# Nine value rows of a feed-forward layer with split weights, whose low halves GpSimd makes

## The chip, the cores and the metric

The program runs on the 8 NeuronCores of one Trainium2 chip at the same time. Each core does its own share of the tokens with the whole set of weights; the cores do not talk to each other. The metric is the device time in microseconds (us) of the slowest core. The kernel before takes 301.32 us, the median of 3 runs (301.13 to 301.7).

The engines of a core are TensorE (PE in the profile; PEld is its weight load), VectorE (DVE), ScalarE (ACT), GpSimd (POOL) and SyncE (SP), which here only starts transfers.

## What is computed

One layer of an encoder on 1024 + 64 tokens of width 1024, all in float32: a gated MLP branch and a windowed attention branch, mixed and added to the input, and then a convolutional feed-forward layer. Only the last is touched:

```python
up = h2 @ w_up                    # h2 = RMSNorm(x) * gain, w_up: 1024 x 5632
a, val = split(up, 2)             # two halves of 2816 columns
c = b_conv + sum(w_conv[i] * a_shifted[i] for i in range(3))
x = x + (gelu(c) * val) @ w_down  # w_down: 2816 x 1024
y = RMSNorm_final(x)
```

## The kernel before, in words

**Units.** Features lie on the 128 partitions and a core's 142 tokens along the free axis. The work is a list of units (`UNITS`); one unit makes 128 output features, from 8 weight tiles of 128x128, into one PSUM bank. The feed-forward layer has 22 tiles of 128 features (`FT`), and the list goes `a 0, val 0, a 1, val 1, ..., a 21, val 21`: an `a` unit makes a gate row, a `val` unit a value row. Then come the down products (`d`). Each engine has a loop of its own over the same list, and its order is fixed by the program; semaphores join them.

**Whole and split units.** TensorE takes a float32 product in one of two ways. A *whole* unit (`whole_product`, L1141) multiplies the float32 weights as they came by the float32 tokens: 8 matmuls, two records each in the profile (L1152). A *split* unit (`product`, L1123) has the weights as a high half in the engine's rounded float32 form (`w_hi`) and a low half in bfloat16 (`w_lo`, the weight less its high half): 8 matmuls of the high half against the high and low halves of the tokens, 284 columns (L1132), and 8 of the low half against the tokens in bfloat16, 142 columns (L1137). `whole(kind, m)` (L114) says which units are whole. Of the value rows these are the even ones, 0 to 3 and 21; of the gate rows 0 to 3 and 21. So from `a 4` on there are three split units and then one whole, over and over.

**Who makes the halves.** The weights of a unit (a slot of 128x1024 float32, 512 KB) come by DMA into a ring of 12 (`RAW`). For a split slot ScalarE makes the high half by a copy (`weight_high`, L547, record L551), five slots ahead of its unit (`AHEAD_HI`), and VectorE the low half by a subtraction (`weight_low`, L758, record L763), three ahead (`AHEAD_LO`). Both have rings of 6 places (`RING`). `slots_ahead(n, ahead)` (L381) lists the split slots that become due at unit n. TensorE waits for a low half by `low_done(n)` (L372): the count of the one semaphore `w_lo_done`. SyncE starts the load of slot n (`load_weights`, L405) when slot n - 12 is done with: for a split slot that is `low_done`, for a whole one the end of its product.

**After the product.** The results of a split unit lie in two regions of the bank. ScalarE copies the low region to `tmp` (`low_region`, L553, record L560), and VectorE adds the two (`total`, L769, record L777). A whole value row from row 2 on is copied out by ScalarE alone (`whole_out`, L562, record L575). For each tile VectorE and ScalarE also do the convolution (L641, L945, L968), the gelu (L646), the gating product (`gated`, L984) and the halves of its result (L653, L654, L988). GpSimd copies the ends of each gate row (`keep_tail`, L495, record L499) once VectorE's step L968 has been done; VectorE waits for that copy before it writes the gate row two tiles on.

Of the kernel before, what the change touches and what calls it, by code (L numbers as in the profile page):

```python
# [23 lines left out]
F32 = mybir.dt.float32  # L24
F32R = mybir.dt.float32r
BF16 = mybir.dt.bfloat16
ALU = mybir.AluOpType
# [13 lines left out]
FT = FF // P  # L41
# [30 lines left out]
UNIT = {u: n for n, u in enumerate(UNITS)}  # L72
# [9 lines left out]
SLOTS_OF, SLOT_COLS, FREED = [], [], []  # L82
# [28 lines left out]
BEFORE_GATES = SLOTS_OF[UNIT["d", 1]][1]  # L111


def whole(kind, m):  # L114

    return {"u": m < 6, "gb": m % 3 == 0, "ga": m % 3 == 1, "pa": m == 0, "pb": m in (0, 1, 4, 7), "o": m < 3 or m == 5,
            "a": m < 4 or m > 20, "val": m % 2 == 0 or m < 4 or m > 20}.get(kind, False)

# [5 lines left out]
SPLIT = [n for unit, mine in enumerate(SLOTS_OF) for n in mine if not WHOLE[unit] and (unit == 0 or mine != SLOTS_OF[unit - 1])]  # L126
# [2 lines left out]
BY_TMP = [not WHOLE[n] and UNITS[n][0] not in ("o", "d") for n in range(len(UNITS))]  # L129
REGIONS = [sum(BY_TMP[i] for i in range(EARLY, n)) for n in range(len(UNITS))]  # L130
PARTIAL_OF = {n: i + 1 for i, n in enumerate(n for n in range(EARLY, len(UNITS)) if not WHOLE[n] and not BY_TMP[n])}
RAW = 12
RING = 6
RING_EXACT = 5
# [62 lines left out]
def program(nc, xt, xact, wall, cols, rows, ws1, ws2, tabs, cache_kt, cache_v, y_out, k_out, v_out, vn_out, conv_out):  # L197
    with ExitStack() as ctx:
        def sem(name):
            return ctx.enter_context(nc.semaphore(name))  # L200
# [121 lines left out]
        x_in = sems("x_in", KT // 2)  # L322
        w_in = sems("w_in", RAW)
        col_in, row_in, tab_in, ws_in, cache_in, xa_in = (sem(n) for n in ("col_in", "row_in", "tab_in", "ws_in", "cache_in", "xa_in"))
        w_hi_done, w_lo_done = sem("w_hi_done"), sem("w_lo_done")
        unit_done, part_done = sem("unit_done"), sem("part_done")
        evacuated = sems("evacuated", BANKS)
        tmp_ready, partial = sem("tmp_ready"), sem("partial")
# [42 lines left out]

        def low_done(n):  # L372

            return w_lo_done, PLACE[n] + 1

        def given_back(n):

# [3 lines left out]
        def slots_ahead(n, ahead):  # L381

            begin = SLOTS_OF[n - 1][-1] + 1 + ahead if n > EARLY else EXACT
            return [c for c in range(begin, min(SLOTS_OF[n][-1] + 1 + ahead, NSLOTS)) if c in PLACE]

        def raw(n):
            return w[:, n % RAW, 0:SLOT_COLS[n]]

# [4 lines left out]
        def high_part(n):  # L393
            return w_hi[:, PLACE[n] % RING, 0:SLOT_COLS[n]]

        def low_part(n):
            if n < EXACT:
                return w_lo_exact[:, PLACE[n] % RING_EXACT, 0:SLOT_COLS[n]]
            return w_lo[:, PLACE[n] % RING, 0:SLOT_COLS[n]]
# [36 lines left out]
        @block.gpsimd  # L436
        def _(pool):
            def factor(n, dst, src):

                pool.wait_ge(mcol_ready, n + 1)  # L440
                pool.tensor_tensor(dst[:], src[:], half_neg[:].broadcast_to([P, src.shape[-1]]), ALU.pow).then_inc(factors, 1)

            def new_keys_values():
                for t in (1, 2):
                    pool.wait_ge(*out_of(UNIT["v", t]))
                pool.dma_start(v_out[0:P], v[:, 1, :]).then_inc(stored, 16)
                pool.dma_start(v_out[P:P + DEC], v[0:DEC, 2, :]).then_inc(stored, 16)
                for b in range(2):
                    pool.wait_ge(*out_of(UNIT["k", b]))
                for h in range(2):  # L450
                    pool.dma_start(k_out[:, h].rearrange("j d t -> d j t"), kz[64 * h:64 * h + 64, :, AC:H4C]).then_inc(stored, 16)

            def penalties():

                pool.wait_ge(tab_in, 16)
                pool.wait_ge(col_in, 16)
                for j in range(NX):
                    pool.tensor_scalar(xbias[:, j, :], xdist, column("x_slope", j), 1.0, ALU.mult, ALU.mult).then_inc(biases, 1)

            def penalty(i):  # L460
                if i >= DEEP:

                    pool.wait_ge(max_step, i - DEEP + 1)
                slope = 2.0 ** (-8.0 * (head_of(*divmod(i, 2)) + 1) / HEADS)
                pool.tensor_scalar(bias[:, i % DEEP, :], dist, -slope * HD ** 0.5, 1.0, ALU.mult, ALU.mult).then_inc(biases, 1)

            def sinks(s):

                pool.wait_ge(sinks_negative, 1)
                if s >= SC_DEEP:  # L470
                    pool.wait_ge(turned, s - SC_DEEP + 1)
                if s < PAIRS:
                    both = sc[:, s % SC_DEEP, :].rearrange("p (h t) -> p h t", h=2)[:, :, 2 * P]
                    first = head_of(s, 0)
                    last = pool.tensor_copy(both, row[:, ROW_SINK + first:ROW_SINK + first + 5:4])
                else:
                    last = pool.tensor_copy(sc[:, s % SC_DEEP, XKEYS:XKEYS + 1], column("x_sink", s - PAIRS))
                last.then_inc(sinks_in, 1)

            def gated_values(h):  # L480

                pool.wait_ge(u_gelu, h + 1)
                pool.wait_ge(s_ready, 2 * h + 2)
                pool.tensor_tensor(a_op[:, 4 * h:4 * h + 4, :], u[:, 4 * h:4 * h + 4, :], s[:, 4 * h:4 * h + 4, :], ALU.mult)\
                    .then_inc(source["a"], 4)

            def gate_the_values(h):

                pool.wait_ge(sig_ready, 1 + h)
                for n in range(4 * h, 4 * h + 4):  # L490
                    pool.wait_ge(*out_of(UNIT["pa", n]))
                pool.tensor_tensor(pa[:, 4 * h:4 * h + 4, :], pa[:, 4 * h:4 * h + 4, :], gate_a[:, 4 * h:4 * h + 4, :], ALU.mult)\
                    .then_inc(gated_a, 1)

            def keep_tail(f):  # L495

                pool.wait_ge(row_step, f + 1)
                ends = a_row[:, f % 2, HB_AT - HALO:].rearrange("p (c t) -> p c t", c=2)[:, :, 0:HALO]
                pool.tensor_copy(tails[:, f], ends).then_inc(tail_kept, 1)  # L499

            def final_gain(n):
                pool.wait_ge(x2_ready, n + 1)
                pool.wait_ge(sq3_ready, n + 1)
                pool.tensor_scalar(x2[:, n, 0:NG], x2[:, n, 0:NG], column("fin_g", n), 1.0, ALU.mult, ALU.mult).then_inc(x2g_ready, 1)

            pool.wait_ge(zeroed, 5)
            factor(0, rcol, mcol)
            new_keys_values()
            penalties()
            for n in range(EARLY, len(UNITS)):  # L510
                kind, m = UNITS[n]
                if kind == "u" and m % 4 == 0:
                    t = m // 4
                    pool.wait_ge(ln_var, t + 1)
                    pool.tensor_tensor(lrstd[:, t:t + 1], lrstd[:, t:t + 1], half_neg[:], ALU.pow).then_inc(ln_factor, 1)
                step = step_at(n)
                if step is not None:
                    if step < PAIRS:
                        penalty(2 * step)
                        penalty(2 * step + 1)  # L520
                    sinks(step)
                if (kind, m) == ("q", 0):

                    pool.wait_ge(unit_done, EARLY)
                    pool.wait_ge(vn_ready, 2)
                    pool.dma_start(vn_out, gv[64:P, 1, :]).then_inc(stored, 16)
                if (kind, m) == ("q", KT - 1):
                    gated_values(0)
                    gated_values(1)
                if (kind, m) in (("pa", 6), ("pb", 0)):  # L530
                    gate_the_values(int(kind == "pb"))
                if (kind, m) == ("a", 0):
                    factor(1, rcol2, mcol2)
                if kind == "a":
                    keep_tail(m)
                if (kind, m) == ("d", 0):
                    pool.wait_ge(tail_kept, FT)

                    pool.dma_start(conv_out, tails[:]).then_inc(stored, 16)
                if kind == "d":  # L540
                    final_gain(m)
            factor(2, rcol2, mcol2)
            pool.wait_ge(stored, 6 * 16)
# [183 lines left out]
        def _(dve):  # L727
# [30 lines left out]
            def weight_low(n):  # L758

                dve.wait_ge(w_hi_done, PLACE[n] + 1)  # L760
                if n < EXACT and PLACE[n] >= RING_EXACT:
                    dve.wait_ge(*given_back(SPLIT[PLACE[n] - RING_EXACT]))
                dve.tensor_tensor(low_part(n), raw(n), high_part(n).bitcast(F32), ALU.subtract).then_inc(w_lo_done, 1)  # L763
# [226 lines left out]
            for n in range(EARLY, len(UNITS)):  # L990
                kind, m = UNITS[n]
                for c in slots_ahead(n, AHEAD_LO):
                    if c != BEFORE_GATES:
                        weight_low(c)
                if not (WHOLE[n] and kind in BY_ACT):
                    if kind in ("u", "gb", "ga", "pa"):
# [456 lines left out]
```

## Time and profile before

| | |
|---|---|
| median of 3 runs | 301.32 us |
| the profiled execution | 302.61 us, its span on the slowest core 300.8 us |
| TensorE matmuls busy | 280.5 us, 93% |
| VectorE busy | 227.3 us, 76% |
| ScalarE busy | 187.6 us, 62% |
| GpSimd busy | 44.6 us, 15% |
| DMA | 77.29 MB, mean 257 GB/s |

The span runs from the first to the last instruction. The busy time of an engine is the time in which at least one of its instructions ran. One instruction's duration is longer than its share of a row of them, since the next one starts before it has ended; what an engine needs for a row of work is read from start to start. The stage of the feed-forward rows with split weights lies between about 187 and 258 us of the span, the down products between about 253 and 290.

### The profile page before, as it was taken

How to read it: one execution, taken by the hardware profiler on the slowest of the kernel's cores; microseconds unless marked ns; L12 is line 12 of the kernel's file. 1: busy time of each engine (PE TensorE's matmuls, PEld its weight loads, DVE VectorE, ACT ScalarE, POOL GpSimd, SP SyncE). 2: the span in 40 equal slices, each digit the busy share in tenths (PEclk: the TensorE clock that was granted, in tenths of full speed). 3: DMA queues.
4: the chain of work that ended last, by engine and by line, in shares of the span. 5: the costliest groups of instructions: out<-in, count | busy, mean ns of one | idle time of the engine just before them, and what ended most of it. 6: DMA issues, size and time to landing. Idle time of an engine off the chain costs nothing.

```text
span 300.8 us, 6563 instructions; the slowest of 8 cores (297.9 to 300.8 us)
## 1 busy us (share of the span) xinstructions
PE 280.5 (93%) x2418; PEld 262.0 (87%) x2418; DVE 227.3 (76%) x534; ACT 187.6 (62%) x386; POOL 44.6 (15%) x77
## 2 busy tenths in 40 slices
PE   0799999999999999999999999999999999999960
PEld 0599888999988888888999999999999999899950
DVE  1686488879787786856788837888999979999920
ACT  3677064567357688666948106988888877787300
POOL 0000251013085140001200000100000001031320
PEclk9999999999999999999999999999999999999995
DMA  7999999999988777789679989999999999996006
GB/s 169 318 335 295 259 351 326 298 314 328 336 275 232 211 192 205 208 212 257 195 248 300 310 249 271 273 295 306 305 290 332 315 276 297 294 308 214 2 0 76
DMA packets 23631, 77.29 MB, mean 257 GB/s; under 512 B 3568, under 2 KB 5008, under 8 KB 23472
## 3 DMA queue, kind: packets, MB, share of 16 engines
q1 hardware_dynamic: 22768, 75.89, 83.9%
q10 hardware_dynamic: 544, 0.29, 0.9%
q0 software_dynamic: 288, 0.70, 0.6%
q8 instruction: 19, 0.31, 0.5%
q14 instruction: 12, 0.10, 0.1%
HBM read 75.59 MB, written 1.27 MB: 256 GB/s over the span
## 4 chain that ended last, share of the span: by engine, by line
PE 88%; DVE 4%; DMA 2%; ACT 1%; issue 1%; POOL 0%; SPq 0%; DVEq 0%; ACTq 0%; POOLq 0%
PE ps L1152 23%; PE ps L1132 21%; PE ps L1116 10%; PE ps L1137 10%; PE ps L1181 7%; PE ps L1097 4%; PE ps L1184 3%; DMA x<-xt 2%; PE ps L1280 2%; PE ps L1239 2%; DVE w_lo L763 1%; PE ps L1262 1%; PE ps L1165 1%; PE ps L1222 1%; PE ps L1199 1%
## 5 line engine op out<-in xcount | busy, mean ns | idle before, releaser
L551 ACT ACTIVATE w_hi<-w 128x1024 fp32r<-128x1024 f32 (+1 forms) x96 | 98.3, 1032 | 22.4 <-DMA w<-wall 17.1
L763 DVE TENSOR_TENSOR w_lo<-w,w_hi 128x1024 bf16<-128x1024 f32 (+1 forms) x84 | 101.5, 1223 | 1.0 <-ACT w_hi L551 0.3
L1132 PE MATMUL ps<-hl,w_hi 128*128 128x284 f32 x480 | 77.9, 304 | 0.0
L1132 PEld LDWEIGHTS ps<-hl,w_hi 128*128 128x128 f32 x480 | 65.3, 189 | 2.8 <-issue 2.7
L1137 PE MATMUL ps<-b,w_lo 128*128 128x142 bf16 x480 | 40.9, 226 | 0.0
L1152 PE MATMUL ps<-a_op,w 128*128 128x142 f32 x256 | 33.5, 286 | 0.1
L1137 PEld LDWEIGHTS ps<-b,w_lo 128*128 128x128 bf16 x480 | 29.7, 98 | 4.0
L560 ACT ACTIVATE tmp<-ps 128x142 f32<-128x142 f32 x56 | 15.9, 285 | 26.5 <-PE ps L1137 26.4
L1152 PEld LDWEIGHTS ps<-a_op,w 128*128 128x128 f32 x256 | 31.7, 190 | 0.4 <-issue 0.4
L1152 PE MATMUL ps<-xn,w 128*128 128x142 f32 x224 | 29.2, 286 | 0.0
L1181 PE MATMUL ps<-ghl,w_hi 128*128 128x280 f32 x176 | 28.5, 303 | 0.6 <-DVE w_lo L763 0.6
L1152 PEld LDWEIGHTS ps<-xn,w 128*128 128x128 f32 x224 | 27.8, 189 | 0.9 <-issue 0.8
L1181 PEld LDWEIGHTS ps<-ghl,w_hi 128*128 128x128 f32 x176 | 23.7, 189 | 0.7 <-DVE w_lo L763 0.7
L1116 PE MATMUL ps<-w_hi,xg_hi 128*128 128x512 f32 (+1 forms) x56 | 19.5, 347 | 0.0
L1116 PE MATMUL ps<-w_lo_exact,xg_hi 128*128 128x512 f32 (+1 forms) x56 | 19.3, 344 | 0.0
L1116 PE MATMUL ps<-w_hi,xg_lo 128*128 128x512 f32 (+1 forms) x56 | 19.2, 344 | 0.0
L945 DVE SCALAR_TENSOR_TENSOR cv<-a_row,col,cv 128x140 f32<-128x140 f32 x44 | 15.6, 355 | 1.0 <-ACT cv L641 0.8
L641 ACT ACTIVATE cv<-a_row,col 128x140 f32<-128x140 f32 x22 | 10.9, 496 | 8.6 <-DVE a_row L968 8.5
L1097 PE MATMUL ps<-xg_hi,w_hi 128*128 128x384 f32 x16 | 7.4, 465 | 9.2 <-ACT xg_hi L589 9.2
L763 DVE TENSOR_TENSOR w_lo_exact<-w,w_hi 128x1024 fp32r<-128x1024 f32 x12 | 14.6, 1242 | 1.7 <-ACT w_hi L551 1.6
L499 POOL COPY tails<-a_row 128x4 f32<-128x4 f32 x22 | 5.6, 255 | 66.9 <-DVE a_row L968 66.9
L1184 PE MATMUL ps<-gb,w_lo 128*128 128x140 bf16 x176 | 15.0, 225 | 0.0
(150 smaller groups left out, 403.0 us busy)
## 6 DMA issues: line engine op xcount, KB each, us to landing
w<-wall SPq DMA_DIRECT2D x128, 512.0 KB, 8.3
w<-wall SPq DMA_DIRECT2D x8, 384.0 KB, 8.7
row<-rows SPq DMA_DIRECT2D x1, 1600.0 KB, 24.1
x<-xt SPq DMA_DIRECT2D x4, 384.0 KB, 8.8
xa<-xa SPq DMA_DIRECT2D x1, 568.0 KB, 13.7
w<-ws SPq DMA_DIRECT2D x1, 512.0 KB, 23.8
tab<-tabs SPq DMA_DIRECT2D x1, 384.0 KB, 11.0
y<-u_merged_x SPq DMA_DIRECT2D x2, 140.0 KB, 5.1
```

The source lines that it names most:

```text
L551: act.activation(high_part(n), raw(n), ACT.Copy).then_inc(w_hi_done, 1)
L560: act.activation(tmp[:, i % 3, :], bank(n)[:, NA:2 * NA], ACT.Copy).then_inc(tmp_ready, 1)
L641: act.activation(cv[:, f % DEEP], a_row[:, f % 2, 0:NG], ACT.Identity, bias=column("conv_b", f), scale=column("conv_w", f))\
L763: dve.tensor_tensor(low_part(n), raw(n), high_part(n).bitcast(F32), ALU.subtract).then_inc(w_lo_done, 1)
L945: dve.scalar_tensor_tensor(c, a[:, i:NG + i], column("conv_w", i * FT + f), c, ALU.mult, ALU.add).then_inc(conv_step, 1)
L1097: last = pe.matmul(bank(n)[:, 0:TOK], a(slot)[:, P * k:P * k + P], b[:, k, :], start=(i, k) == (0, 0), stop=(i, k) == (2, KT - 1), skip_gr ...
L1116: last = pe.matmul(bank(first + t)[:, 0:width], b[:, k, at:at + P], a(slot)[:, width * (k % per):][:, 0:width], start=k == 0 and i == 0, s ...
L1132: pe.matmul(bank(n)[:, 0:2 * NA], high_part(slot)[:, P * k:P * k + P], hl[:, k].rearrange("p h t -> p (h t)"), start=k == 0, stop=k == KT ...
L1137: last = pe.matmul(bank(n)[:, 0:NA], low_part(slot)[:, P * k:P * k + P], b[:, k, :], start=False, stop=k == KT - 1, skip_group_check=True)
L1152: last = pe.matmul(bank(n)[:, 0:NA], raw(slot)[:, P * k:P * k + P], src[:, k, :], start=k == 0, stop=k == KT - 1)
L1181: pe.matmul(bank(n)[:, 0:2 * NG], high_part(slot)[:, P * (k - k0):P * (k - k0) + P], ghl[:, k].rearrange("p h t -> p (h t)"), start=k == 0 ...
L1184: last = pe.matmul(bank(n)[:, 0:NG], low_part(slot)[:, P * (k - k0):P * (k - k0) + P], gb16[:, k, :], start=False, stop=k == FT - 1, skip_ ...
```

## The change

The value rows 4, 6, ..., 20 are split and no longer whole. Their low halves are made by GpSimd, in front of its other work for the unit four ahead of the one that needs them, with a semaphore of their own (`w_lo_by_pool`). VectorE's loop leaves these slots out, and `low_done` gives the one semaphore or the other. By the lists as they were, ScalarE makes the nine high halves and the `tmp` copies, VectorE the nine totals, and the slots of these rows are given back with the low half.

```diff
-            "a": m < 4 or m > 20, "val": m % 2 == 0 or m < 4 or m > 20}.get(kind, False)
+            "a": m < 4 or m > 20, "val": m < 4 or m > 20}.get(kind, False)
...
+LOW_BY_POOL = [("val", m) for m in range(4, FT - 1, 2)]
+BY_POOL = [n for n in SPLIT if n in [SLOTS_OF[UNIT[u]][0] for u in LOW_BY_POOL]]
+BY_DVE = [n for n in SPLIT if n not in BY_POOL]
+AHEAD_POOL = 4
...
         def low_done(n):
-            return w_lo_done, PLACE[n] + 1
+            return (w_lo_by_pool, BY_POOL.index(n) + 1) if n in BY_POOL else (w_lo_done, BY_DVE.index(n) + 1)
...
+            def weight_low(n):
+                pool.wait_ge(w_hi_done, PLACE[n] + 1)
+                pool.tensor_tensor(low_part(n), raw(n), high_part(n).bitcast(F32), ALU.subtract).then_inc(w_lo_by_pool, 1)
...
             for n in range(EARLY, len(UNITS)):
                 kind, m = UNITS[n]
+                for c in slots_ahead(n, AHEAD_POOL):
+                    if c in BY_POOL:
+                        weight_low(c)
...
                 for c in slots_ahead(n, AHEAD_LO):
-                    if c != BEFORE_GATES:
+                    if c != BEFORE_GATES and c not in BY_POOL:
                         weight_low(c)
```

## Rows read from the trace of the kernel before

**Rows 1.** Chain of waits: start us, us, engine, tile, line, count.
```profile
226.73 1.99 PE ps L1152 x16
...
230.29 1.09 PE ps L1132 x8
231.38 0.52 PE ps L1137 x8
...
233.52 1.99 PE ps L1152 x16
...
257.30 0.88 DVE w_lo L763
258.23 1.30 PE ps L1181 x8
```
**Rows 2.** Stretch: us, busy PE, PEld, DVE, ACT, POOL, clock, DMA share, GB/s.
```profile
187.20:258.20 71.00, 70.48 (x658) 68.44 (x656) 64.78 (x166) 60.53 (x156) 5.81 (x21) 1.00 0.97 296
```
**Rows 3.** Timeline, VectorE in one cycle: start us, us, engine, line, operation, out<-in.
```profile
226.54 0.29 DVE L777 TENSOR_TENSOR vv<-ps,tmp 128x140 f32<-128x140 f32 x1
226.75 1.21 DVE L763 TENSOR_TENSOR w_lo<-w,w_hi 128x1024 bf16<-128x1024 f32 x1
227.89 0.30 DVE L777 TENSOR_TENSOR a_row<-ps,tmp 128x142 f32<-128x142 f32 x1
...
228.37 0.22 DVE L968 SCALAR_TENSOR_TENSOR a_row<-a_row,col 128x4 f32<-128x4 f32 x1
...
229.21 1.22 DVE L763 TENSOR_TENSOR w_lo<-w,w_hi 128x1024 bf16<-128x1024 f32 x1
230.75 0.31 DVE L777 TENSOR_TENSOR a_row<-ps,tmp 128x142 f32<-128x142 f32 x1 [0.32 <-ACT tmp L560]
```
**Rows 4.** Waits, 191 to 258 us: who waited for whom, us, times, longest.
```profile
DVE a_row L777 <- ACT tmp L560: 5.1, 9, 1.3
```
**Rows 5.** Timeline, ScalarE in the same cycle.
```profile
231.14 1.05 ACT L551 ACTIVATE w_hi<-w 128x1024 fp32r<-128x1024 f32 x1
232.09 0.28 ACT L560 ACTIVATE tmp<-ps 128x142 f32<-128x142 f32 x1
...
233.55 0.29 ACT L560 ACTIVATE tmp<-ps 128x142 f32<-128x142 f32 x1 [0.80 <-PE ps L1137]
```
**Rows 6.** Timeline, GpSimd in the same cycle.
```profile
228.65 0.26 POOL L499 COPY tails<-a_row 128x4 f32<-128x4 f32 x1 [3.55 <-DVE a_row L968]
```
**Rows 7.** Timeline, GpSimd and VectorE at 141 us.
```profile
141.65 1.41 POOL L492 TENSOR_TENSOR s_pa<-s_pa,gate_a 128x568 f32<-128x568 f32 x1 [13.76 <-ACT gate_a L633]
142.72 0.30 DVE L777 TENSOR_TENSOR s_pa<-ps,tmp 128x142 f32<-128x142 f32 x1 [2.26 <-ACT tmp L560]
```
**Rows 8.** Timeline, GpSimd and VectorE at 84 us.
```profile
84.59 3.77 POOL L484 TENSOR_TENSOR a_op<-u_merged_x,s_pa 128x568 f32<-128x568 f32 x2
...
84.84 2.25 DVE L763 TENSOR_TENSOR w_lo<-w,w_hi 128x1024 bf16<-128x1024 f32 x1
```
**Rows 9.** Timeline, GpSimd and VectorE at 148 us.
```profile
147.76 0.74 DVE L755 TENSOR_TENSOR hl<-o_x,hl 128x568 fp32r<-128x568 f32 x1
148.01 1.74 POOL L492 TENSOR_TENSOR s_pa<-s_pa,gate_a 128x568 f32<-128x568 f32 x1 [4.95 <-DVE s_pa L777]
148.42 2.42 DVE L763 TENSOR_TENSOR w_lo<-w,w_hi 128x1024 bf16<-128x1024 f32 x1
```
**Rows 10.** Timeline, VectorE early in the feed-forward stage.
```profile
190.53 0.36 DVE L945 SCALAR_TENSOR_TENSOR cv<-a_row,col,cv 128x140 f32<-128x140 f32 x1 [0.80 <-ACT cv L641]
```
**Rows 11.** Timeline, GpSimd and VectorE at 264 us.
```profile
263.87 2.36 DVE L763 TENSOR_TENSOR w_lo<-w,w_hi 128x1024 bf16<-128x1024 f32 x2
264.48 1.92 POOL L504 TENSOR_SCALAR u_merged_x<-u_merged_x,col 128x140 f32<-128x140 f32 x1 [11.32 <-ACT sq L664]
```
**Rows 12.** Stretches at the end of the span, as rows 2.
```profile
290.00:292.00 2.00, 0.85 (x8) 0.80 (x8) 0.16 (x1) 0.00 (x0) 1.04 (x2) 1.00 0.00 0
292.00:294.00 2.00, 0.17 (x3) 0.07 (x1) 1.51 (x4) 0.00 (x0) 0.00 (x0) 0.73 0.17 49
```

More of the change, by code:

```diff
@@ L324, in program @@
         col_in, row_in, tab_in, ws_in, cache_in, xa_in = (sem(n) for n in ("col_in", "row_in", "tab_in", "ws_in", "cache_in", "xa_in"))
-        w_hi_done, w_lo_done = sem("w_hi_done"), sem("w_lo_done")
+        w_hi_done, w_lo_done, w_lo_by_pool = sem("w_hi_done"), sem("w_lo_done"), sem("w_lo_by_pool")
         unit_done, part_done = sem("unit_done"), sem("part_done")
```

## The prediction

> **What bounds the kernel now.** I read the chain of waits first. Through the feed-forward rows it runs along TensorE's matmuls back to back: a split unit is 1.09 + 0.52 = 1.61 us, a whole one 1.99, and from one whole value row to the next, two feed-forward tiles, it is 6.79 us (226.73 to 233.52). At the stage's end it leaves TensorE: VectorE's low half of 257.30 is what the product of 258.23 waited for [rows 1]. The busy times of the stage, 187.20 to 258.20, say how little stands behind TensorE's 70.48 of 71.0 us: VectorE has 64.78, ScalarE 60.53, GpSimd 5.81 [rows 2]. VectorE's timeline gives its need for the two tiles, start to start [rows 3]: a 128x1024 low half 1.14 (226.75 to 227.89), three of them 3.42; the small operations of one `a` tile 1.32 (227.89 to 229.21), twice 2.64; the total of a split value row 0.21 (226.54 to 226.75). Sum 6.27 us of 6.79. What is left is mostly waiting for ScalarE's copies, 0.32 at 230.75 and 5.1 us over the stage [rows 4]. ScalarE has 0.80 idle in such a cycle, and a high half costs it 0.95 (231.14 to 232.09) [rows 5].
>
> **The change, part by part.**
>
> TensorE: nine value rows (m = 4, 6, ..., 20) go from whole to split, 9 x (1.99 - 1.61) = 3.4 us less. Its cycle becomes 4 x 1.61 = 6.44.
>
> ScalarE: nine more high halves of 0.95. The copy of the low region takes the place of the copy of the whole row, of the same size, at nothing. Its cycle becomes 6.79 - 0.80 + 0.95 = 6.94, or some 0.3 less where it has slack that doesn't show as a wait. That alone is above TensorE's 6.44; VectorE's new cycle, below, is longer and hides it.
>
> VectorE: nine more totals, 9 x 0.21 = 1.9 us. Its own low halves stay as many as they were.
>
> GpSimd: nine subtractions of 128x1024 with two inputs in SBUF. It has the time: here it does a copy of 0.26 us per tile [rows 6]. The kernel before has no such instruction on it; the nearest is a 128x568 multiplication with two inputs. One alone, at 141.65, took 1.41 us [rows 7]. Of two at 84.59, 3.77 together, the second could run once VectorE's low half was over (84.84 + 2.25 = 87.09) and ended at 88.36: 1.27 us [rows 8]. By proportion 1024 elements are 2.29 (from 1.27) or 2.54 (from 1.41); if 0.2 of the 1.27 were fixed, 2.13. I take 2.25, nearest to the row with VectorE at work beside it, and keep 2.13 and 2.54 as ends. (GPSIMD Engine Reference, section 3.1, of the Trainium skill measures 4497 ns for a two-input addition of 2048 elements; an estimate from it is 2.25 for 1024, and by it the sum would be the same.)
>
> Where this collides: GpSimd and VectorE do not run side by side when both read two SBUF operands. The low half at 84.84 took 2.25 where the one at 229.21 took 1.22; it began 0.25 after GpSimd's multiplication [rows 3, 8]. At 148.01 it is plainer: GpSimd's multiplication lasts to 149.75, and the low half begun at 148.42 took 2.42, so it ended 1.09 after GpSimd, about its bare length; GpSimd itself took 1.74 and not 1.41, since VectorE's subtraction from 147.76 to 148.50 came first [rows 9]. One stops for the other's whole instruction. Not stopped is an operation that reads PSUM and one SBUF tile: 0.30 at 142.72, inside GpSimd's multiplication [rows 7]. In the feed-forward cycle every operation of VectorE but the totals reads two SBUF tiles, so each of the nine subtractions is taken out of VectorE's time.
>
> Where it falls: GpSimd's subtraction for value row m + 2 stands behind its copy of tile m's tail, which starts at 228.65 where VectorE's step for it is at 228.37 [rows 3, 6]. VectorE then has 0.7 us of small operations and a low half ahead of it, all on two SBUF tiles: no idle time of its own lies under the hold. The exception is the first subtraction, early in the stage, where VectorE stood idle 0.80 before 190.53 [rows 10]; the hold covers that.
>
> The wait that is added: a value row's matmuls wait for GpSimd, and behind them stands all of TensorE. GpSimd gets its turn at 228.9, 2.2 us after the value row of 226.73 begins, and the next one is due 6.44 after that: its 2.25, and 1.14 more if one low half goes first, fit in. GpSimd's next tail copy now stands behind the subtraction; VectorE asks for it two tiles later. The weight queue waits, for these nine slots, for GpSimd's subtraction and not for the end of the product, which is earlier: no cost. High halves keep a ring of six places that now turns in six units and not in eight; ScalarE's two units of lead over VectorE remain.
>
> So VectorE becomes the bound: 6.27 + 0.21 + 2.25 = 8.73 us a cycle against TensorE's 6.44. The sum over the stage is VectorE's: +1.9 (totals) + 9 x 2.25 = 20.3 (holds) - 5.1 (its waits for ScalarE's copies, gone since TensorE is now ahead of it) - 0.8 (under the first hold) - 0.9 (in about half of the holds a 0.21 total runs under it) = **+15.4 us**. TensorE's 3.4 us are not taken off: they become waiting. Behind 258.23 nothing changes, as the down products are TensorE's, and the chain enters them through VectorE already.
>
> The rule against a row: SBUF — State Buffer, section "SBUF: two separate sides", of the Trainium skill says that whichever of the two starts first gets the shared pair for the whole instruction. The row at 264.48 is not quite so: GpSimd's 128x140 multiplication began during the first of two low halves (263.87, 2.36 together) and was over at 266.40, so it let the second pass [rows 11]. If GpSimd gets in behind the small operations, as by the rule, no total runs under a hold: +16.3. If it gets in behind a low half, as in the row, a total often comes next: +14.4. The 0.9 above stands between.
>
> The profiled execution took 302.61 us, 1.8 more than its span of 300.8 and 1.3 more than the median of the runs shown, 301.32. The changed kernel: 302.61 + 15.4 = 318.0 in a profiled execution, **316.7 us timed**.
>
> **The rivals.**
>
> *Only the large operations stop.* No row shows a 140-element operation of VectorE stopped by GpSimd. If these pass, a hold costs what is left of it when VectorE comes to its low half, about 0.6 later: 9 x 0.6 = 5.4 less, 311. Against it: they read two SBUF tiles as the large ones do.
>
> *The two run side by side*, and the kernel is faster. Then VectorE needs 6.48 a cycle, TensorE 6.44, and ScalarE 6.6 to 6.9 is the bound: against 6.79 between 0.2 less and 0.1 more, over nine cycles 299.5 to 302.2, likeliest 300.3. It decides where a subtraction costs VectorE under some 0.3 us. Rows 8 and 9 speak against it.
>
> *GpSimd is let in too late.* If VectorE's stream passes it over again and again, as one low half did at 264.48, TensorE stops at the value row, VectorE runs dry behind its lead of three units, and GpSimd's 2.25 and a restart (a unit of 1.61, a copy of 0.29) lie open: some 2 us more a cycle, 18 in all, 335. Against it: totals and waits break VectorE's stream in every cycle.
>
> *TensorE's clock falls.* TensorE will wait 2.3 us in a cycle. The granted clock is 1.00 over 290 to 292, where it was busy 0.85 of 2.0 us, and 0.73 over the next 2.0, where it was busy 0.17 [rows 12]. At half speed a cycle is 12.9; over three cycles that is 3 x 4.2 = 12.6 more, 329. Against it: no single wait is longer than a hold.
>
> **How the numbers follow.** The forecast has 0.70, with a range of its own: holds of 2.13 to 2.54 are -1.1 to +2.6; all totals or none under them -1.0 to +0.9; a handover of 0 to 0.15 at each, 0 to +1.4; old waits that stay, 0 to +2: about 313 to 322. Large operations only 0.14, side by side 0.05, too late 0.07, clock 0.04. The range reaches from 308 to 324: it takes in the first rival and leaves out about 0.18. A measurement of this kernel can tell some 0.2% (0.6 us) from no change: faster 0.04, within it 0.02, slower 0.94.
>
> **What would show it.** In each feed-forward cycle after, one VectorE operation on two SBUF tiles is about 2.2 us longer and lies inside a GpSimd subtraction; VectorE is busy nearly all of the stretch; TensorE has 3.4 us less of matmuls there and waits 15 to 19 us in all for VectorE's low halves; ScalarE's idle time grows. It would be wrong if GpSimd's subtractions ran beside low halves of 1.22, if TensorE waited for GpSimd's low half rather than VectorE's, if the granted clock fell below 1.00 between 190 and 270, or if a cycle took 6.5 to 6.8 us.

## The result and the profile after

The changed kernel takes 318.45 us (median of 4 runs, 317.98 to 318.99) against 301.51 for the kernel before in the same comparison. The ratio is 1.055, 95% interval 1.053 to 1.057: 16.9 us slower, where 15.4 slower (316.7 us, range 313 to 322) was forecast. In some executions part of the cores show a lower granted clock and the time is several per cent longer; the times and ratios here leave those executions out. The profiled execution took 317.98 us with a span of 315.8, so 2.2 lie around the span and not 1.8.

The engines' busy times and two groups of the page of the changed kernel:

```profile
PE 284.4 (90%) x2418; PEld 263.9 (84%) x2418; DVE 245.8 (78%) x543; ACT 196.4 (62%) x395; POOL 67.1 (21%) x86
...
L514 POOL TENSOR_TENSOR w_lo<-w,w_hi 128x1024 bf16<-128x1024 f32 x9 | 22.8, 2532 | 0.1
L1001 DVE TENSOR_TENSOR ghl<-gsrc,ghl 128x140 fp32r<-128x140 f32 x22 | 19.5, 893 | 0.0
```

GpSimd's nine subtractions take 2.5 us in the mean: eight take 2.4 to 2.5, and the first, which begins during one of VectorE's low halves, 3.25. The second group is the odd one: an operation of 140 elements, which takes 0.30 where nothing is beside it, has a mean of 0.89.

The feed-forward stretch of the changed kernel, in the columns of [rows 2], and its waits:

```profile
187.00:273.00 86.00, 74.25 (x649) 69.92 (x648) 81.95 (x170) 67.89 (x163) 28.21 (x30) 0.92 0.84 244
```
```profile
ACT cv L654 <- DVE a_row L981: 12.2, 13, 2.3
PE ps L1145 <- DVE w_lo L776: 11.8, 8, 2.3
...
DVE a_row L790 <- ACT tmp L573: 2.0, 2, 1.4
```

Before, TensorE was busy 70.48 of 71.0 us there and VectorE 64.78 [rows 2]. Now VectorE is busy 81.95 of 86, TensorE waits 11.8 us for VectorE's low halves, ScalarE waits for VectorE's gate rows, and VectorE's own wait for ScalarE's copies is down from 5.1 [rows 4] to 2.0 us.

One cycle in the timeline of the changed kernel shows where VectorE's time goes:

```profile
221.13 0.30 DVE L997 TENSOR_TENSOR gsrc<-vv,cv 128x140 f32<-128x140 f32 x1
221.22 2.45 POOL L514 TENSOR_TENSOR w_lo<-w,w_hi 128x1024 bf16<-128x1024 f32 x1
...
221.35 2.48 DVE L1001 TENSOR_TENSOR ghl<-gsrc,ghl 128x140 fp32r<-128x140 f32 x1
...
223.75 1.21 DVE L776 TENSOR_TENSOR w_lo<-w,w_hi 128x1024 bf16<-128x1024 f32 x1
...
225.02 1.31 PE L1145 MATMUL ps<-hl,w_hi 128*128 128x284 f32 x8 [1.99 <-DVE w_lo L776]
...
229.88 2.46 POOL L514 TENSOR_TENSOR w_lo<-w,w_hi 128x1024 bf16<-128x1024 f32 x1
```

GpSimd starts while VectorE's gating product runs, which keeps its 0.30, and the next operation, 140 elements on two SBUF tiles, takes 2.48 instead of 0.30. The low half behind it comes 2.2 us late, and TensorE stands 1.99 us for it. From one subtraction to the next it is 229.88 - 221.22 = 8.66 us, where two tiles took 6.79 before [rows 1].

The copies of the tiles' ends on GpSimd make good marks, as there is one for each tile. Changed kernel, tiles 2, 6, 18 and 21:

```profile
186.98 0.26 POOL L504 COPY tails<-a_row 128x4 f32<-128x4 f32 x1 [3.26 <-DVE a_row L981]
...
203.52 0.26 POOL L504 COPY tails<-a_row 128x4 f32<-128x4 f32 x1 [3.55 <-DVE a_row L981]
...
255.68 0.26 POOL L504 COPY tails<-a_row 128x4 f32<-128x4 f32 x1 [3.55 <-DVE a_row L981]
...
267.60 0.26 POOL L504 COPY tails<-a_row 128x4 f32<-128x4 f32 x1 [3.78 <-DVE a_row L981]
```

The kernel before, the same tiles:

```profile
188.05 0.26 POOL L499 COPY tails<-a_row 128x4 f32<-128x4 f32 x1 [3.26 <-DVE a_row L968]
...
201.40 0.26 POOL L499 COPY tails<-a_row 128x4 f32<-128x4 f32 x1 [3.55 <-DVE a_row L968]
...
242.12 0.26 POOL L499 COPY tails<-a_row 128x4 f32<-128x4 f32 x1 [3.55 <-DVE a_row L968]
...
251.95 0.26 POOL L499 COPY tails<-a_row 128x4 f32<-128x4 f32 x1 [3.34 <-DVE a_row L968]
```

From tile 2 to tile 21 it is 80.62 us after and 63.90 before: 16.7 more, nearly the whole of the loss. Of it 3.2 come up to tile 6 (16.54 against 13.35), 11.4 in the six cycles between tiles 6 and 18 (52.16 against 40.72), and 2.1 after. From here on this length from tile 2 to tile 21 is called the stage. In the kernel before it is 63.90 to 63.92 on all eight cores, where the whole spans differ by up to 2.9, as cores reach tile 2 at different times. In the changed kernel it is 79.87 to 79.92 on four cores and 80.62 to 80.67 on the other four, the one shown among them; the part on TensorE's clock says why.

### The profile page after: what moved, and what is told of

Read it like the earlier page. It is cut to its first block, busy times and chain, and to the rows that moved or that the text cites. A ratio compares the mean times of both kernels' runs of the same rounds, so it can differ in the third digit from the quotient of the medians.

```text
span 315.8 us, 6599 instructions; the slowest of 8 cores (314.1 to 315.8 us)
## 1 busy us (share of the span) xinstructions
PE 284.4 (90%) x2418; PEld 263.9 (84%) x2418; DVE 245.8 (78%) x543; ACT 196.4 (62%) x395; POOL 67.1 (21%) x86
## 4 chain that ended last, share of the span: by engine, by line
PE 66%; DVE 20%; issue 5%; ACT 3%; DMA 2%; POOL 0%; SPq 0%; DVEq 0%; ACTq 0%; POOLq 0%
PE ps L1165 15%; PE ps L1145 14%; PE ps L1129 10%; DVE w_lo L776 8%; PE ps L1194 7%; PE ps L1150 6%; PE ps L1110 4%; DVE ghl L1001 4%; PE ps L1197 3%; DVE cv L958 2%; DVE gsrc L997 2%; DMA x<-xt 2%; PE ps L1293 2%; PE ps L1252 2%; PE ps L1275 1%
## 5 line engine op out<-in xcount | busy, mean ns | idle before, releaser
L564 ACT ACTIVATE w_hi<-w 128x1024 fp32r<-128x1024 f32 (+1 forms) x105 | 107.6, 1033 | 22.0 <-DMA w<-wall 16.8
L776 DVE TENSOR_TENSOR w_lo<-w,w_hi 128x1024 bf16<-128x1024 f32 (+1 forms) x84 | 103.8, 1250 | 1.0 <-ACT w_hi L564 0.3
L1145 PE MATMUL ps<-hl,w_hi 128*128 128x284 f32 x552 | 93.9, 314 | 11.8 <-DVE w_lo L776 11.8
L1145 PEld LDWEIGHTS ps<-hl,w_hi 128*128 128x128 f32 x552 | 78.9, 198 | 16.1 <-DVE w_lo L776 13.3
L1150 PE MATMUL ps<-b,w_lo 128*128 128x142 bf16 x552 | 49.3, 233 | 0.0
L1150 PEld LDWEIGHTS ps<-b,w_lo 128*128 128x128 bf16 x552 | 36.1, 101 | 4.9 <-issue 0.2
L573 ACT ACTIVATE tmp<-ps 128x142 f32<-128x142 f32 x65 | 18.4, 283 | 24.4 <-PE ps L1150 24.3
L514 POOL TENSOR_TENSOR w_lo<-w,w_hi 128x1024 bf16<-128x1024 f32 x9 | 22.8, 2532 | 0.1
L1001 DVE TENSOR_TENSOR ghl<-gsrc,ghl 128x140 fp32r<-128x140 f32 x22 | 19.5, 893 | 0.0
L446 POOL TENSOR_TENSOR rcol<-mcol,half_neg 128x2 f32<-128x2 f32 (+1 forms) x3 | 3.5, 1155 | 60.0 <-DVE mcol L758 60.0
```

The lines of the kernel that those rows point to most:

```text
L514: pool.tensor_tensor(low_part(n), raw(n), high_part(n).bitcast(F32), ALU.subtract).then_inc(w_lo_by_pool, 1)
L564: act.activation(high_part(n), raw(n), ACT.Copy).then_inc(w_hi_done, 1)
L573: act.activation(tmp[:, i % 3, :], bank(n)[:, NA:2 * NA], ACT.Copy).then_inc(tmp_ready, 1)
L1001: dve.tensor_tensor(ghl[:, f, 1, :], gsrc[:, f % DEEP, :], ghl[:, f, 0, :].bitcast(F32), ALU.subtract).then_inc(g_lo, 1)
L1145: pe.matmul(bank(n)[:, 0:2 * NA], high_part(slot)[:, P * k:P * k + P], hl[:, k].rearrange("p h t -> p (h t)"), start=k == 0, stop=k == KT ...
L1150: last = pe.matmul(bank(n)[:, 0:NA], low_part(slot)[:, P * k:P * k + P], b[:, k, :], start=False, stop=k == KT - 1, skip_group_check=True)
```

## The experiments

**Theories.** *Stop*: a GpSimd instruction that reads SBUF stops VectorE's operations on two SBUF tiles for its own length, and VectorE, with little time to spare, becomes the bound. Rivals: *split* (the cost is in splitting the rows: totals, high halves, rings of six) and *late* (TensorE waits for GpSimd's semaphore).

The stage of each kernel, the median over its eight cores, read as above:

| kernel | GpSimd beside VectorE, each of nine | stage, us | time against before |
|---|---|---|---|
| before | nothing | 63.91 | 1 |
| no_input | constant to 1024 elements, 0.95 us | 63.91 | 1.000 (0.998 to 1.003) |
| one_input | one input of 1024, 1.11 us | 65.41 | 302.9 in one run |
| two_inputs | two inputs of 1024, 2.5 us | 77.58 | 1.046 (1.041 to 1.050) |
| low_by_vector | nothing; nine rows split | 71.29 | 1.025 (1.021 to 1.028) |
| narrow | two inputs of 128, 0.53 us; nine rows split | 65.05 | 1.004 (1.003 to 1.006) |
| changed kernel | two inputs of 1024, 2.45 us; nine rows split | 80.27 | 1.055 (1.053 to 1.057) |
| filled | the same, TensorE's waits filled | 79.91 | 1.054 (1.052 to 1.056) |
| three_rows | nothing; three rows split | 63.84 | 1.000 (0.999 to 1.001) |

**GpSimd's work without the split.** Put into the kernel before, behind the copy of tiles 2, 4, ..., 18:

```diff
+            def extra():
...
+                pool.tensor_tensor(spare, row[:, ROW_G:ROW_G + D], row[:, ROW_B:ROW_B + D], ALU.subtract).then_inc(extra_done, 1)
...
+                if kind == "val" and m % 2 == 0 and 2 <= m <= 18:
+                    extra()
```

> The kernel before, all its rows whole as they were, plus nine GpSimd subtractions of 128x1024 float32 (two SBUF inputs, into a tile that nobody reads any more) at the places where the changed kernel makes the low halves. If such an instruction stops VectorE's two-input operations for its whole length: 9 x 2.25 = 20.3, less 5.1 of VectorE's waits and 0.8 under the first one, +14.4 us, about 316. If the cost of the change lies in the split of the rows (totals, high halves, rings): no change, 301.5. If it lies in TensorE's wait for GpSimd: no change either.

1.046, about 13.7 us more, with every row whole and nothing that waits for GpSimd but its own next instruction. The timeline of its core 6, GpSimd and the stopped operation:

```profile
219.86 2.52 POOL L514 TENSOR_TENSOR bias<-row 128x1024 f32<-128x1024 f32 x1
220.00 2.54 DVE L1003 TENSOR_TENSOR ghl<-gsrc,ghl 128x140 fp32r<-128x140 f32 x1
...
228.38 2.51 POOL L514 TENSOR_TENSOR bias<-row 128x1024 f32<-128x1024 f32 x1
```

The same stop of the same small operation, and a cycle of 8.52 us. So *late* is not needed for it, and *split* neither: together they have at most the other 3.2 us.

**One input.** The nine instructions are now `pool.tensor_scalar(spare, row[:, ROW_G:ROW_G + D], 1.0, 1.0, ALU.mult, ALU.mult)`.

> As the run with two inputs, but each of the nine GpSimd instructions is a multiplication by a constant, 128x1024 with one SBUF input. If any GpSimd instruction that reads SBUF stops VectorE for its length (some 1.1 us by the 0.44 us that 256 elements took): 9 x 1.1 = 9.9, less 5.9 of waits, +4 us, about 305.5. If only two GpSimd inputs collide: no change, 301.5.

```profile
215.04 1.11 POOL L514 TENSOR_SCALAR bias<-row 128x1024 f32<-128x1024 f32 x1
215.17 1.13 DVE L1003 TENSOR_TENSOR ghl<-gsrc,ghl 128x140 fp32r<-128x140 f32 x1
216.23 1.21 DVE L778 TENSOR_TENSOR w_lo<-w,w_hi 128x1024 bf16<-128x1024 f32 x1
...
222.15 1.11 POOL L514 TENSOR_SCALAR bias<-row 128x1024 f32<-128x1024 f32 x1
```

One input stops VectorE too, by 1.13 - 0.30 = 0.83 us, and the cycle is 7.11: VectorE's need of 6.27 [rows 3] and 0.83. The total fell short of the expectation: the stage is 1.5 longer and not 4. A hold is shorter than the instruction's duration, and cycles of 7.11 lose 0.3 each against 6.79, so most of 0.83 went into time that VectorE had. Up to tile 6 nothing is lost at all (13.36 us against 13.35). The total rests on a single run, the stage on its eight cores.

**No input.** The nine instructions are now `pool.memset(spare, 0.0)`.

> As the run with two inputs, but each of the nine GpSimd instructions writes a constant to 128x1024, with no input. If it is GpSimd's reading that stops VectorE: no change, 301.5, and VectorE's operations keep their bare lengths inside it. If any GpSimd access to SBUF does: 9 times its length of about 1 us, less 5.9, +3 us, about 304.5.

```profile
214.07 0.95 POOL L514 MEMSET bias<- 128x1024 f32 x1
214.22 0.29 DVE L1003 TENSOR_TENSOR ghl<-gsrc,ghl 128x140 fp32r<-128x140 f32 x1
214.44 1.21 DVE L778 TENSOR_TENSOR w_lo<-w,w_hi 128x1024 bf16<-128x1024 f32 x1
```

Inside GpSimd's 0.95 us VectorE's operation keeps its 0.29, and the stage is that of the kernel before to 0.01. It is GpSimd's reading that collides.

**The split without GpSimd.** The kernel before with the line of `whole` changed as in the change, and nothing else, so that VectorE makes the nine low halves.

> The nine value rows are split as in the change, but VectorE makes their low halves as it makes all others; GpSimd has no new work. If the changed kernel's cost is GpSimd's hold: VectorE now has 9 x (1.14 + 0.21) = 12.2 more and loses 5.9 of waits, +6 us, about 307.5, so that it costs far less without the helper. If the cost lies in the split (totals, high halves, rings of six): +15 us or more, 317.

1.025, 7.4 us more: less than half of the change's cost. The copies of three tiles in a row:

```profile
219.98 0.27 POOL L499 COPY tails<-a_row 128x4 f32<-128x4 f32 x1 [3.55 <-DVE a_row L968]
223.78 0.26 POOL L499 COPY tails<-a_row 128x4 f32<-128x4 f32 x1 [3.54 <-DVE a_row L968]
227.59 0.26 POOL L499 COPY tails<-a_row 128x4 f32<-128x4 f32 x1 [3.54 <-DVE a_row L968]
```

Two tiles take 227.59 - 219.98 = 7.61 us, and VectorE's sum is 6.27 + 0.21 + 1.14 = 7.62. So VectorE pays 1.14 for a low half that it makes and 2.2 for one that GpSimd makes: the helper costs the engine that it helps nearly twice what it saves it.

**A short hold.** The changed kernel with an eighth of the columns; the rest of these nine low halves is left out:

```diff
-                pool.tensor_tensor(low_part(n), raw(n), high_part(n).bitcast(F32), ALU.subtract).then_inc(w_lo_by_pool, 1)
+                pool.tensor_tensor(low_part(n)[:, 0:P], raw(n)[:, 0:P], high_part(n)[:, 0:P].bitcast(F32), ALU.subtract).then_inc(w_lo_by_pool, 1)
```

> The changed kernel, but GpSimd makes only the first 128 of the 1024 columns of each of its nine low halves; the other columns keep what the ring held, so that much of the computation is left out. Everything else of the change is there: the split, the totals, the high halves, the semaphore. If the cost is the length of GpSimd's hold (some 0.3 us now): VectorE needs 6.27 + 0.21 + 0.3 = 6.8 a cycle, as much as before, and the time falls by some 17 us to 300.5 to 302. If TensorE's wait for a semaphore of GpSimd's or the split costs: 315 or more.

```profile
222.45 0.53 POOL L514 TENSOR_TENSOR w_lo<-w,w_hi 128x128 bf16<-128x128 f32 x1
222.58 0.56 DVE L1001 TENSOR_TENSOR ghl<-gsrc,ghl 128x140 fp32r<-128x140 f32 x1
...
229.20 0.53 POOL L514 TENSOR_TENSOR w_lo<-w,w_hi 128x128 bf16<-128x128 f32 x1
```

With the hold nearly gone, 15 of the 16.9 us are gone. The stop is 0.56 - 0.30 = 0.26 and the cycle 6.75 = 6.27 + 0.21 + 0.26. It is no faster than before although TensorE needs only 6.44: VectorE, which has no wait in this cycle, is at its limit with a stop of only 0.26. The time is 1.3 us above the kernel before, a little over what was expected, and the stage shows 1.1 of that. The cycles are not longer. It lies at the start: tiles 2 to 4 take 8.1 us here (3.99 + 4.10 between copies) and 6.4 before, and 0.6 of that comes back after tile 18. There, in the changed kernel, ScalarE makes a high half more ahead of a step of the convolution, and VectorE waits for that step:

```profile
186.19 1.04 ACT L564 ACTIVATE w_hi<-w 128x1024 fp32r<-128x1024 f32 x1
...
190.42 0.36 DVE L958 SCALAR_TENSOR_TENSOR cv<-a_row,col,cv 128x140 f32<-128x140 f32 x1 [1.75 <-ACT cv L654]
```

The wait was 0.80 before [rows 10], and is 1.7 in this run too: 0.95 of the 1.7 that the start is longer.

**TensorE's clock.** In the changed kernel the granted clock over the stretch of the stage is 0.92 to 0.94 on the eight cores, and on the core shown the chain of waits passes through TensorE at its end:

```profile
258.43 1.22 DVE w_lo L776
259.70 1.67 PE ps L1145 x8
261.36 0.97 PE ps L1150 x8
262.33 1.84 PE ps L1145 x8
...
266.83 0.31 DVE a_row L787
...
272.95 0.88 DVE w_lo L776
273.88 1.17 PE ps L1194 x7
```

Eight matmuls of the high half take up to 1.84 us there and 1.09 in [rows 1]. The test fills TensorE's waits:

```diff
+                if kind in ("a", "val") and 6 <= m <= 19 or (kind, m) == ("a", 20):
...
+                    for k in range(6):
+                        pe.matmul(ps[:, value_bank, 0:NA], b0[:, k, 0:P], b0[:, k, :], start=True, stop=True)
```

> The changed kernel, and TensorE does six more bfloat16 matmuls of 142 columns (0.39 us) into an unused bank ahead of each unit from a 6 to a 20, in time that it waits through. If the lower clock late in the stage is part of the time: the clock stays at full, the products between VectorE's last low half for a gate row and the next gate row take 5.2 and not 7.0 us, 1.8 less than the changed kernel, about 316.7. If the clock is beside the path: no change from 318.5, or more where the matmuls get in the way.

The stretch and the end of the chain in this run (its slowest core reached the stage 2.4 us later than the core shown above):

```profile
187.00:275.00 88.00, 81.98 (x844) 77.71 (x842) 84.28 (x174) 70.55 (x166) 28.29 (x30) 1.00 0.75 244
```
```profile
260.85 1.21 DVE w_lo L776
...
268.50 0.30 DVE a_row L787
...
274.62 0.88 DVE w_lo L776
275.55 1.29 PE ps L1194 x8
```

The clock over this stretch is 1.00 on the core shown (0.98 to 1.00 on the eight). From the last low half for a gate row to the gate row it is 7.65 us and not 8.40: 0.75 saved. The stage is now 79.89 to 79.93 on all eight cores, which in the changed kernel only four reach. The last split products of the stage tell the two kinds of core of the changed kernel apart, here core 1 (80.62) and core 6 (79.87):

```profile
262.08 2.10 PE L1145 MATMUL ps<-hl,w_hi 128*128 128x284 f32 x8
```
```profile
261.40 1.29 PE L1145 MATMUL ps<-hl,w_hi 128*128 128x284 f32 x8
```

So the lower clock costs 0.7 us on the cores where it meets the last split units, and nothing in the stage of the others; the 0.4 between the medians of the table lies between the two. The times, 1.054 against 1.055 with intervals that overlap, do not show it. The expected 1.8 was too much: in most of the stage the lower clock falls into time that TensorE would wait anyway.

**Fewer rows.** With VectorE's own sum one can ask how many rows it could take: the kernel before with the rows 8, 12 and 16 split as well.

> The kernel before with three more value rows split (8, 12 and 16), their low halves made by VectorE; GpSimd has no new work. If VectorE's time is what limits the split: nine cycles cost TensorE 61.1 - 3 x 0.38 = 60.0 us and VectorE 56.4 + 3 x (1.14 + 0.21) = 60.5, so VectorE's old waits take it up and TensorE wins up to 1.1, some 0.5 to 1.1 us faster, 300.4 to 301. If a split cycle that VectorE does not keep up with (7.62 against 6.41) stops TensorE at once: 3 x 0.83 = 2.5 us slower, 304.

No change (1.000, 0.999 to 1.001), the stage 0.07 shorter. VectorE's wait for ScalarE's copies fell from 5.1 to 1.9 us, so its idle time was indeed used up, but TensorE's saving did not reach the end: neither case of the expectation came out. The kernel before seems to stand about at the balance of the two engines in this stage; that is argued, not shown.

**Rows elsewhere.** The six whole gate units (`gb` 0, 3, 6, `ga` 1, 4, 7) lie where VectorE is busy only 35 of 50 us (100 to 150 us).

> Not the change, but what its study points to: the kernel before with the six whole gate units (gb 0, 3, 6 and ga 1, 4, 7) split, their low halves made by VectorE, GpSimd without new work. In this stage, 100 to 150 us, VectorE is busy 35.3 of 50 us and ScalarE 37.7. If what decides is whether VectorE has time of its own for a row (1.14 + 0.21 = 1.35 us, six rows 8.1 us of 14.7 idle): TensorE's 6 x 0.38 = 2.3 us come off, 299.2. If VectorE's idle time there lies in waits that it can't use (on the attention steps) or the rings stop it: no change or slower, 301.5 to 304.

> As the run before with five of the six gate units split (gb 0 stays whole, as it falls into the attention steps, where VectorE is busiest). If VectorE keeps up everywhere: 5 x 0.38 = 1.9 us less, 299.6, 0.4 above the run with six. If the sixth one costs: this one is the faster of the two.

All six: 1.001 (0.999 to 1.003). Five: 0.998 (0.996 to 0.999), 0.7 us faster than before, by less than half of the forecast, and the only version here whose interval lies below 1. The sixth one shows in TensorE's waits from 60 to 186 us, first with six, then with five split; the kernel before has none there:

```profile
PE ps L1239 <- DVE st L901: 1.3, 1, 1.3
```
```profile
PE ps L1239 <- DVE st L901: 0.6, 1, 0.6
```

TensorE stands at an attention score for VectorE's maximum. Two more tried to save that wait:

> The kernel before with four of the six whole gate units split (gb 6, ga 1, 4, 7), low halves by VectorE; gb 0 and gb 3, beside the attention steps where TensorE waited 0.6 us for VectorE with gb 3 split and 1.3 us with gb 0 too, stay whole. If that wait was what the fifth row cost: TensorE wins 4 x 0.38 less what a split unit is slower behind an attention step (1.75 and not 1.61), about 1 to 1.4 us, 300.2 to 300.5, and no wait of TensorE is left in 90 to 130 us. If VectorE is short of time there all the same: 301 or more.

> As the run before with only ga 1, 4 and 7 split. If each row is worth 0.25 to 0.38 where VectorE has time: 0.8 to 1.1 us less, 300.5 to 300.8, some 0.3 above the run with four. If the gain comes from elsewhere: the same as the run with four.

Their ratios, 0.999 (0.996 to 1.003) and 0.998 (0.994 to 1.001), are too wide to tell them from the kernel before or from each other. Their traces do say something: with four split the same wait is there (0.58 us on core 0) though `gb` 3 is whole, and with three there is none. So it goes with `gb` 6, and the run with four, built to lose the wait, kept it.

## Why the prediction came out as it did

*Who becomes the bound, and why.* As forecast: VectorE, through GpSimd's hold. Shown by two_inputs (the hold alone makes 13.7 of the 16.9 us), no_input (nothing without a read) and narrow (15 of 16.9 gone with the length). TensorE did not wait for GpSimd: all its waits in the stage are for VectorE's low halves.

*The cycle.* Forecast 8.73, measured 8.66. The hold: 2.25 was taken; the stops of the eight that met a busy VectorE are 2.17 to 2.20 (2.48 to 2.50 - 0.30 on the small operation six times, 2.49 - 0.30 on the gating product, 3.39 - 1.22 on a low half), 17.4 in all. GpSimd's own rows are some 0.27 longer than the stops (2.45 against 2.18, 1.11 against 0.83, 0.53 against 0.26); what that part is, no run shows.

*The terms that were off*, which nearly cancel. Old waits: 5.1 were taken off, 2.0 stayed, 1.4 of them at the stage's end (0.9 on core 6, whose last products ran at full speed). Of the first hold 0.80 was to lie under VectorE's waiting, and 1.45 was charged; all of it lay there, since that wait itself became 1.75, with ScalarE's added high half in front. ScalarE's nine high halves were called hidden: eight leave no wait of VectorE behind, the first does. Totals of 0.21 were to run under half of the holds: none did. Put together with the measured sizes: 1.9 + 17.4 - (5.1 - 2.0) + (1.75 - 0.80) = 17.2, against 16.7 by the tile marks on the two profiled cores. Against the forecast that is 1.45 and 0.6 less for the holds, and 2.0, 0.95 and 0.9 more for the rest. The cycle was understood; that the total came within 1.5 us is in part the luck of misses on both sides. The terms named for the range add up to 314.6 to 323.6 and not to the stated 313 to 322; the result lies in both.

*The rule against a row.* By the row at 264.48 [rows 11] a second low half passes while GpSimd waits. In the changed kernel GpSimd began while a small operation ran, or just after it, and stopped the very next one, eight times of eight. SBUF — State Buffer, section "SBUF: two separate sides", of the Trainium skill states that whichever of the two starts first has the shared pair for its whole instruction. These eight agree with it. That its sum, +16.3, is nearer to 16.9 than +15.4 speaks less for it, as other terms were off by more.

*The rivals.* "Only the large operations stop" is refuted by the timeline: seven of eight stops hit 140 elements. "Side by side" is refuted by every hold, and narrow, with a stop of 0.26 left, wins nothing: its cycle is VectorE's 6.75. What the split would win with no stop at all, no run shows. "Too late" did not happen. "TensorE's clock falls" did happen, with a price of 0 to 0.75 us a core by the filled run and not 12.6; the step that failed there is the reckoning that a slower TensorE lengthens the cycle, when it had 2.2 us of waiting in each. So the clock below 1.00, named as a sign of being wrong, was none. And TensorE's waits for VectorE are 11.8 us in the stage, not 15 to 19, since slow matmuls fill part of what would be waiting; for the same reason its busy time rose, and the 3.4 us less of matmuls can't be read from it.

*What stays open.* 0.4 us of the loss lies outside the span (2.2 against 1.8), and so it does in narrow and filled, which share GpSimd's low halves, but not in two_inputs (1.8); no run settles why. Why three split rows win nothing although VectorE had time stays open too.

## What to carry to other kernels

Before work goes to GpSimd, look whether it reads SBUF and whether VectorE works on two SBUF tiles meanwhile: then most of its time is taken from VectorE, and here 2.2 us were taken to save 1.14. An idle engine is no free engine where its work stops the one that is nearly the bound; count the hold in that engine's cycle, start to start, and compare cycles, not busy shares. A trade that takes from the bound and gives to an engine 8% below it needs the second engine's sum for one cycle first: 6.27 of 6.79 left no room for another 1.35.

## What the runs showed of the hardware

The stop comes with GpSimd's reads and grows with its length: 0.26 us for two inputs of 128 elements, 0.83 for one input of 1024, 2.18 for two of 1024, none for a write of 1024. The size of the stopped operation made no difference: 2.18 for one of 140 elements, 2.17 for one of 1024.

TensorE's granted clock fell with waits no longer than 2.3 us between 6 to 8 us of matmuls: 0.92 over the stage on the core shown, with eight products of the high half at up to 1.84 us behind a wait of 1.99, against 1.09 at full clock. With the waits filled up, the longest left 1.9, it was 1.00 on the core shown and 0.98 at the least.
